# Softmax sums packed four to a bank, query projection spread over score tiles, and four waits moved

**Trace summary.** How to read it: one execution, slowest core, us unless ns; L and a number is a source line. 1 busy time by engine, 2 the same in 40 slices (tenths; PEclk the granted TensorE clock), 3 DMA queues, 4 the chain that set the end, 5 groups by cost and what they waited for, 6 DMA issues and landing times.

```text
span 1749.1 us, 23280 instructions; the slowest of 8 cores (1736.8 to 1749.1 us)
## 1 busy us (share of the span) xinstructions
PE 1684.1 (96%) x8501; PEld 825.9 (47%) x8648; DVE 643.8 (37%) x1110; ACT 414.9 (24%) x683; POOL 112.1 (6%) x215
## 2 busy tenths in 40 slices
PE   5899999999999999999999799999999999999897
PEld 2344555555555455555554444444444444444343
DVE  0263111111112366566666533432121211213477
ACT  0210010011011445566555422411101011010111
POOL 2100000000000000000000010011010110100000
PEclk9899999999999999999999899999999999999999
DMA  9975334444463855657755252446657484443722
GB/s 139 192 126 95 93 73 90 92 94 91 92 134 65 200 102 124 114 136 152 150 91 131 48 96 39 83 68 95 109 84 121 68 132 78 73 79 66 236 110 83
DMA packets 74061, 185.54 MB, mean 106 GB/s; under 512 B 9184, under 2 KB 38496, under 8 KB 67808
## 3 DMA queue, kind: packets, MB, share of 16 engines
q0 software_dynamic: 30384, 110.18, 39.4%
q1 hardware_dynamic: 43568, 73.87, 14.7%
HBM read 268.76 MB, written 25.43 MB: 168 GB/s over the span
## 4 chain that ended last, share of the span: by engine, by line
PE 93%; DMA 3%; issue 1%; DVE 1%; ACT 1%; POOL 0%; another core or an unknown queue 0%; DVEq 0%; ACTq 0%; POOLq 0%
PE ps L514 38%; PE ps L554 10%; PE ps L569 9%; PE ps L697 9%; PE ps L708 6%; PE ps L610 4%; PE ps L594 3%; PE ps L617 3%; PE ps L498 3%; PE ps L490 3%; DMA R_MG<-wBvg 2%; PE ps L480 2%; PE ps L562 2%; DMA R_XT<-wo 2%; PE ps L473 0%
## 5 line engine op out<-in xcount | busy, mean ns | idle before, releaser
L514 PE MATMUL ps<-R_XT,R_P 128*128 128x512 bf16 x3005 | 678.0, 380 | 14.1 <-DVE rden L1079 9.3
L514 PEld LDWEIGHTS ps<-R_XT,R_P 128*128 128x128 bf16 x3072 | 299.0, 98 | 364.9 <-issue 15.6
L809 ACT ACTIVATE R_P<-ps 128x512 bf16<-128x512 f32 (+1 forms) x320 | 173.7, 555 | 36.5 <-PE ps L594 21.2
L697 PE MATMUL ps<-R_Y,R_P 128*128 128x512 bf16 x752 | 167.4, 379 | 0.9
L554 PE MATMUL ps<-R_P,R_Y 128*128 128x384 bf16 x1024 | 167.7, 326 | 0.0
L569 PE MATMUL ps<-R_MG,R_P 128*128 128x512 bf16 x751 | 165.9, 379 | 0.9
L844 ACT ACTIVATE R_P<-ps 128x512 f32<-128x512 f32 x96 | 57.3, 597 | 418.4 <-PE ps L514 418.4
L1070 DVE TENSOR_TENSOR R_P<-R_P 128x512 bf16<-128x512 bf16 (+2 forms) x336 | 122.0, 374 | 60.1 <-ACT R_P L809 54.8
L1150 DVE TENSOR_TENSOR rden<-ps,R_P 128x512 f32<-128x512 f32 x32 | 22.1, 692 | 320.0 <-PE ps L697 320.0
L554 PEld LDWEIGHTS ps<-R_P,R_Y 128*128 128x128 bf16 x1024 | 100.2, 98 | 67.1
L697 PEld LDWEIGHTS ps<-R_Y,R_P 128*128 128x128 bf16 x768 | 75.1, 98 | 90.9 <-issue 0.5
(11 more groups left out here) (124 smaller groups left out, 1151.8 us busy)
## 6 DMA issues: line engine op xcount, KB each, us to landing
R_P<-wA POOLq DMA_DIRECT2D x96, 512.0 KB, 6.0
R_P<-xc POOLq DMA_DIRECT2D x8, 1536.0 KB, 14.2
R_P<-wbr POOLq DMA_DIRECT2D x48, 256.0 KB, 4.8
R_MG<-kT_scr SPq DMA_DIRECT2D x8, 1024.0 KB, 20.4
R_MG<-v_scr SPq DMA_DIRECT2D x8, 1024.0 KB, 21.3
kT_scr<-R_P SPq DMA_DIRECT2D x8, 768.0 KB, 4.1
v_scr<-R_P SPq DMA_DIRECT2D x16, 384.0 KB, 2.7
R_Y<-wA POOLq DMA_DIRECT2D x8, 512.0 KB, 18.7
```

Source lines behind the costliest of these rows:

```text
L514: i = h.matmul(PS[bank_of[0]][:, :], lhsT=ws[sl][:, kc, :], rhs=xT[:, kc, half * 512:(half + 1) * 512], start=kc == 0, stop=kc == 15)
L697: i = h.matmul(PS[b][:, :], lhsT=wbr_sb[fc % 2][br][:, kc, :], rhs=Y[:, br * 8 + kc, half * 512:(half + 1) * 512], start=kc == 0, stop=kc ...
L809: h.activation(out=pT[k % 8][:, 0:w], in_=PS[banks.of("s", hd, ui)][:, 0:w], func=AF.Exp, scale=SCALE_A).then_inc(act_exp.handle, act_exp. ...
```

**Old kernel.**

| | before |
|---|---|
| time of the profiled execution | 1750.64 us |
| its span, slowest core | 1749.1 us (cores 1736.8 to 1749.1) |
| granted clock, mean | 0.989 |
| TensorE busy | 1684.1 us, 96% |
| VectorE, ScalarE, GpSimd busy | 643.8, 414.9, 112.1 us |
| TensorE busy, 590 to 1230 us (attention) | 625.62 of 640 us |
| ScalarE busy there | 286.44 us |
| chain that ended last | TensorE 93%, transfers 3% |

**Computes.**

```python
proj = x @ w_in        # x: (2, 4096, 2048); q, k, v, z, u, v_g, z_g, q_c, z_c, gates
sel = top_k(q . mean(k_block), 3)            # past blocks of 256 keys, for every query
logits = [q . k over the 3 chosen blocks, q . k over the own block (causal)] * 128 ** -0.5
p = softmax(logits)                          # in float32
y_a = (p @ v) * silu(z_a)
...
merged = gates0 * (y_a @ w_branch_attn) + gates1 * (y_g @ w_branch_sgu) + gates2 * (y_c @ w_branch_mem)
out = layer_norm(2 ** 0.25 * x + merged @ w_out)
```

**Modification.** The sums with ones of four units become four matmuls with 32 columns of ones each, which write partitions 0 to 31, 32 to 63, 64 to 95 and 96 to 127 of bank 2, once in four units. At the end of a half VectorE copies the bank, and one float32 matmul with a matrix of 1/32 adds the four quarters and spreads them over all partitions. The semaphore for free buffers now counts groups of four. The unit of the diagonal tiles of the first half comes first instead of last. The second half of the next query projection goes to bank 3, one matmul a unit over 16 units, where it had stood in units 2 and 3. Outside attention: the last two steps of the first projection go tile by tile; small loads of SyncE wait for two more transfers; ScalarE loads its first table early; bank 3 moves to the end of the ring of memory attention; the fourth quarters of the first two output tiles come after their first three; and the norm's last two steps are split between VectorE and GpSimd, with three stores a tile.

```diff
-                  (half, None, [((g + i, 0), a + 128 * i, a + 128 * i + 128) for i in range(4)])]
+                  (half, g + 3, [((g + 3, r), a + 384, h1) for r in (1, 2, 3)])]
+        diagonal = (half, None, [((g + i, 0), a + 128 * i, a + 128 * i + 128) for i in range(4)])
+        units.insert(0 if half == 0 else len(units), diagonal)
...
+        O_ORDER = [(tt, q) for tt in range(2) for q in range(3)] + [(0, 3), (1, 3)] + [(tt, q) for tt in range(2, 8) for q in range(4)]
+        ALL8, SCORES, SIDE, PAIR = tuple(range(8)), (4, 5, 6, 7), (4, 5, 6, 7, 3), (6, 7)
...
+            for tt in range(8):
+                r = rr[tt % 6][:, 1408:2048]
+                e.wait_ge(act_ln, "n", tt, 0)
+                e.wait_ge(l_lng)
+                h.tensor_tensor(out=r, in0=r, in1=lng_b[:, 1408:2048], op=ALU.mult).then_inc(pool_o.handle, pool_o.up("g", tt))
+                e.wait_ge(pool_o, "g", tt)
+                e.wait_ge(l_lnb)
+                h.tensor_tensor(out=r, in0=r, in1=lnb_b[:, 1408:2048], op=ALU.add).then_inc(pool_o.handle, pool_o.up("y", tt))
...
-            e.wait_ge(l_vg[8])
+            e.wait_ge(l_vg[10])
...
-                for j in range(2):
-                    cs = slice(1024 * j, 1024 * j + 1024)
-                    e.wait_ge(dve_o, "y", tt, j)
+                for j in range(3):
+                    cs = (slice(0, 768), slice(768, 1408), slice(1408, 2048))[j]
+                    if j < 2:
+                        e.wait_ge(dve_o, "y", tt, j)
+                    else:
+                        e.wait_ge(pool_o, "y", tt)
...
-            for kc in range(16):
+            for kc in range(14):
                 e.wait_ge(l_xo[kc if kc < 2 else kc // 2 + 1])
                 e.wait_ge(l_vg[kc if kc < 2 else kc // 2 + 1])
                 for tt in range(8):
-                    i = h.matmul(PS[tt][:, :], lhsT=xT[:, kc, tt * 128:(tt + 1) * 128], rhs=wB[:, 0, kc, :], start=kc == 0, stop=kc == 15)
-                    if kc == 15:
-                        i.then_inc(pe_proj.handle, pe_proj.up("vg", tt, 0))
+                    h.matmul(PS[tt][:, :], lhsT=xT[:, kc, tt * 128:(tt + 1) * 128], rhs=wB[:, 0, kc, :], start=kc == 0, stop=False)
+            e.wait_ge(l_xo[8])
+            e.wait_ge(l_vg[8])
+            for tt in range(8):
+                for kc in (14, 15):
+                    i = h.matmul(PS[tt][:, :], lhsT=xT[:, kc, tt * 128:(tt + 1) * 128], rhs=wB[:, 0, kc, :], start=False, stop=kc == 15)
+                i.then_inc(pe_proj.handle, pe_proj.up("vg", tt, 0))
...
-                    banks.take(e, (2 + half,), ("d", hd, half), (dve_fin, hd, half, "r"))
                 e.wait_ge(dve_msk, hd, ui)
                 first, last = ui == FIRST[half], ui == LAST[half]
                 p, base = pT[(hd * NU + ui) % 8], 512 * half
                 c = 0
                 for n, ((kg, r), x0, x1) in enumerate(parts):
                     end = last and n == len(parts) - 1
-                    h.matmul(PS[half][:, x0 - base:x1 - base], lhsT=vh_sb[hd % 2][:, k_pos(kg, r), :], rhs=p[:, c:c + x1 - x0], start=first, stop=end)
+                    h.matmul(PS[half][:, x0 - base:x1 - base], lhsT=vh_sb[hd % 2][:, k_pos(kg, r), :], rhs=p[:, c:c + x1 - x0], start=first and n == 0, stop=end)
                     c += x1 - x0
-                if g is None:
-                    i = h.matmul(PS[2 + half][:, :], lhsT=onesb[:], rhs=p, start=first, stop=last)
-                else:
-                    c = 0
-                    for (kg, r), x0, x1 in parts:
-                        i = h.matmul(PS[2 + half][:, x0 - base:x1 - base], lhsT=onesb[:], rhs=p[:, c:c + x1 - x0], start=first, stop=False)
-                        c += x1 - x0
-                i.then_inc(pe_att.handle, pe_att.up("pv", hd, ui))
+                if ui % 4 == 3:
+                    sums(hd, ui // 4)
+
+            def sums(hd, four):
+
+                half = UNITS[4 * four][0]
+                first, last, base = 4 * four == FIRST[half], 4 * four + 3 == LAST[half], 512 * half
+                if first:
+                    banks.take(e, (2,), ("d", hd, half), (dve_fin, hd, half, "d"))
+                for n in range(4):
+                    for j in range(4):
+                        _, g, parts = UNITS[4 * four + j]
+                        if g is None and n == 0:
+                            x0, x1, c = base, base + 512, 0
+                        elif g is not None and n < len(parts):
+                            x0, x1, c = parts[n][1], parts[n][2], sum(b - a for _, a, b in parts[:n])
+                        else:
+                            continue
+                        p = pT[(hd * NU + 4 * four + j) % 8]
+                        i = h.matmul(PS[2][32 * j:32 * j + 32, x0 - base:x1 - base], lhsT=onesb[:, 0:32], rhs=p[:, c:c + x1 - x0],
+                                     start=first and n == 0, stop=last and (g is None or n == len(parts) - 1))
+                i.then_inc(pe_att.handle, pe_att.up("pv", hd, four))
+
+            def quarters(hd):
+
+                e.wait_ge(dve_c, "quart")
+                for half in (1, 0):
+                    e.wait_ge(dve_fin, hd, half, "d")
+                    b = banks.take(e, (2,) if half else (3,), ("den", hd, half), (dve_fin, hd, half, "r"))
+                    h.matmul(PS[b][:, :], lhsT=quart[:], rhs=dsb[half], start=True, stop=True).then_inc(pe_att.handle, pe_att.up("den", hd, half))
...
-                    if ui < LAG:
-                        proj(SCORES, *early, ui // 2, range(8 * (ui % 2), 8 * (ui % 2) + 8))
+                    if ui < 4:
+                        proj(SCORES, *early, 0, range(4 * ui, 4 * ui + 4))
+                    elif ui < 20:
+                        proj((3,), *early, 1, range(ui - 4, ui - 3))
...
+                quarters(hd)
...
+            for tt, q in O_ORDER:
+                e.wait_ge(l_wo[q][0])
+                e.wait_ge(l_wo[q][1])
+                e.wait_ge(dve_mrg, 15, 0 if tt < 4 else 1, "out")
+                b = banks.take(e, ALL8, ("o", tt, q), (dve_o, "r", tt, q))
+                for kc in range(16):
+                    i = h.matmul(PS[b][:, :], lhsT=merged[:, kc, tt * 128:(tt + 1) * 128], rhs=wo_kc(q, kc), start=kc == 0, stop=kc == 15)
+                i.then_inc(pe_o.handle, pe_o.up(tt, q))
...
+            e.wait_ge(dve_c, "ones")
+            h.activation(out=nmr[:, 0:1], in_=onesb[:, 0:1], func=AF.Gelu_apprx_tanh).then_inc(act_ln.handle, act_ln.up("table"))
...
-                        e.wait_ge(pe_att, "pv", (k - 8) // NU, (k - 8) % NU)
+                        e.wait_ge(pe_att, "pv", (k - 8) // NU, (k - 8) % NU // 4)
...
-                    if ui == 1 and nxt < 8:
+                    if ui == 3 and nxt < 8:
                         q_in(nxt)
-                    if ui == 1 and nxt == 8:
+                    if ui == 3 and nxt == 8:
...
+                for j in range(3):
+                    cs = (slice(1408, 2048), slice(0, 768), slice(768, 1408))[j]
...
+            h.memset(quart[:], 1.0 / 32.0).then_inc(dve_c.handle, dve_c.up("quart"))
...
+            def take_sums(hd, half):
+                e.wait_ge(pe_att, "pv", hd, LAST[half] // 4)
+                if hd >= 1:
+                    e.wait_ge(pe_att, "den", hd - 1, half)
+                h.tensor_copy(out=dsb[half], in_=PS[2][:, :]).then_inc(dve_fin.handle, dve_fin.up(hd, half, "d"))
+
             def finish(hd, half):
                 cs = slice(half * 512, half * 512 + 512)
-                e.wait_ge(pe_att, "pv", hd, LAST[half])
+                e.wait_ge(pe_att, "den", hd, half)
                 if half == 1:
                     e.wait_ge(dve_fin, hd, 0, "y")
                 elif hd >= 1:
                     e.wait_ge(dve_fin, hd - 1, 1, "y")
-                h.reciprocal(out=rden[:], in_=PS[2 + half][:, :]).then_inc(dve_fin.handle, dve_fin.up(hd, half, "r"))
+                h.reciprocal(out=rden[:], in_=PS[banks.of("den", hd, half)][:, :]).then_inc(dve_fin.handle, dve_fin.up(hd, half, "r"))
...
+                    if ui == LAST[0] + LAG:
+                        take_sums(hd, 0)
+                    if ui == 18 and nxt < 8:
                         q_in(nxt)
-                    if ui == 3 and nxt == 8:
+                    if ui == 18 and nxt == 8:
                         qc_in(0)
+                take_sums(hd, 1)
```

More of the change, by code:

```diff
@@ L89, in attention_units @@
                   (half, g + 2, [((g + 2, 2), a + 256, h1), ((g + 2, 3), a + 256, h1)]),
-                  (half, g + 3, [((g + 3, r), a + 384, h1) for r in (1, 2, 3)]),
-                  (half, None, [((g + i, 0), a + 128 * i, a + 128 * i + 128) for i in range(4)])]
+                  (half, g + 3, [((g + 3, r), a + 384, h1) for r in (1, 2, 3)])]
+        diagonal = (half, None, [((g + i, 0), a + 128 * i, a + 128 * i + 128) for i in range(4)])
+        units.insert(0 if half == 0 else len(units), diagonal)
     return units
@@ L157, in build @@
         kmt = sbt("kmt", [128, 8, 16], F32)
```

(43 more changed lines are left out.)

**Estimate beforehand.** TensorE was taken to bound the kernel: 1750 us less 13 (packed sums 16, minus 3 for ScalarE) and less 22 (waits and tail) gave 1715; it said 1717, range 1698 to 1738.

**Effect.** Run time stayed within half a per cent, down by 0.3%.

The kernel after takes 0.997 of the time before, with a 95% interval of 0.996 to 0.998: about 5 us of 1750. The profiled execution took 1748.75 us, its slowest core 1747.1 us (1749.1 before). Runs with one die at a lower clock are left out of the ratios; in the last two experiments the profile itself has such a die, and their stages are read from the other cores.

What follows compares the result with a forecast made beforehand.

Steps and rivals of the forecast that it cites:

- The tail after the last matmul began: End of the kernel: about 1 us shorter, as GpSimd takes 640 of 2,048 norm columns and ScalarE's first piece gets narrower.
- The new order of output tiles: Output projection: the 6.9 us wait for the output weights goes behind three more tiles.
- The packed sums: Attention: sums with ones, about 63 us (named as 361 matmuls), run four at once, giving about 16 us net.
- ScalarE as the new limit: Attention: exponentials (555 ns) become slower than a TensorE unit without projection work (about 0.5 us), taking back some 3 us.
- The wait for the reciprocal before memory attention: Before memory attention: the 9.3 us wait goes, since its bank comes last in the ring.
- The waits in the second half of the first projection: First projection, second half: of waits of 3.9 and 3.5 us, 5 us together come off.

Runs made afterwards that it cites:

- the last two experiments: Packed sums alone in the kernel before, ratio 0.9874; and the kernel after with VectorE alone in the norm and the query projection where it was, ratio 0.9801.

**Why the prediction was wrong, and where it was right.**

The forecast was 1717 us, 33 us less than before; the measured gain is about 5 us. The main cause is two new costs that it did not hold. GpSimd's share of the norm slows VectorE and with it the end of the kernel: the time from the last matmul's start to the end went from 13.0 to 26.4 us. The query projection, spread over more score tiles, makes TensorE wait at each head's start, about 12 us over the eight heads; the forecast had no term for it. With VectorE alone in the norm the kernel took 0.9918 of the time before instead of 0.997, with the query projection back in its old place 0.9892, and with both undone 0.9801 (its lowest time was 1720.39 us). That this last figure is near the forecast doesn't make the forecast's terms right: the tail, the output order and the first projection each came out otherwise, as told below.

**The tail after the last matmul began: forecast 1 us shorter, measured 13.4 us longer (13.0 to 26.4). This is the step of the sum that failed most.** It counted the 640 of 2,048 columns that move to GpSimd as a saving, left out what both engines do to each other, and did not ask whether VectorE keeps up with TensorE in the tiles before the last. The parts of the 13.4 us: VectorE reaches the last bank 10.2 us after the last matmul began instead of 0.5; its steps from there take 10.0 us instead of 9.1; and 6.1 us pass from its last step to the end instead of 3.3. VectorE's 768-wide multiplications and additions take 1,482 and 2,104 ns with GpSimd at work and 959 without. In the trace both end 0.81 us after the GpSimd step beside which they began, so they look held up until it is over rather than slowed in proportion; no run tests that apart. So a tile costs VectorE 14.13 us, against 13.8 of TensorE, and a backlog never drains; with VectorE alone in the norm a tile costs it 13.2 us, and the tail was 16.3 us. With GpSimd's two steps left out and all else kept (the last 640 columns then lack the norm's gain and bias), the tail was 12.3 us and the kernel took 0.9892 of the time before.

The Trainium skill, in "GPSIMD Engine Reference", section "Specifications", says that GpSimd's SBUF interfaces are shared with VectorE, with contention for VectorE instructions that have two SBUF inputs. The trace agrees: the two-input steps that run beside GpSimd's take 1.5 and 2.2 times as long. Whether a step with one input is spared no run here shows, since none ran beside GpSimd.

**The new order of output tiles, with the fourth quarters of the first two behind their first three: forecast 6.9 us for the wait for the output weights, right in the stage and partly lost in the tail.** The output projection went from 119.6 to 110.3 us on the slowest core, 2.4 us more than the wait: behind a wait of 6.9 us the granted clock had been 0.86 from 1634 to 1650 us, in the mean between its two levels of 1.2 and 2.4 GHz, and with the new order there is no wait and the clock is 1.00 from 1611 to 1720 us. On a core whose wait was 2.2 us the clock stayed at 1.00 and the stage took 112.7 us. But the new order completes the first tile only with the seventh quarter, and VectorE starts with a backlog. With VectorE alone in the norm (13.2 us a tile) it still takes the last bank 3.8 us after the last matmul began, and the tail is 16.3 us; so the new order gives 9.3 us and takes 3.3 back. With the natural order and the split kept, the tail is 20.3.

**The packed sums: right, and of the right size.** Forecast were 63 us of sums before, 16 for streaming, 17 for entering and leaving the packed form, 14 for the float32 matmuls that add the four quarters, so 16 us net, less 3 for ScalarE. (The 361 recorded matmuls that it named leave out the 16 of the diagonal units, which have a line of their own; the 63 us come from the columns and hold.) The group of four took 0.42 us instead of 0.86, and the float32 matmuls 0.86 us each, 13.8 us in all. With the packed sums and their unit order alone in the kernel before, attention got shorter by about 17 us, of which 5.2 to 5.6 were a shorter wait for the reciprocal: about 12 us for the packing, where 13 were forecast. By the measured prices, 80 groups at 0.42 us and 13.8 us for the float32 matmuls, it would be 15 to 16 us, an estimate. Some 1.3 to 2.9 us of the difference are new short waits for VectorE (its mixing step 1.3 to 1.7 us, the masked exponentials up to 1.2); the rest is open. The Trainium skill, in "FP8 and Floating Point Precision", section "TensorE Precision Notes", gives four passes for a float32 matmul; the trace agrees, with 0.86 us against 0.22 for bf16.

**ScalarE as the new limit: forecast 3 us, at most 1.3 us measured, and the spread query projection, put at nothing, cost about 12.** Waits for exponentials, or for the masking step behind them, were 1.3 us or less on every core of the kernel after, with the projection back in its place and with the packed sums alone. Instead the spread projection left four matmuls instead of eight between score units, so that the copy that frees its bank, and VectorE's mixing step, came too late: 5.8, 5.3 and 0.8 us (the last for the last head's copy), about 12 us over the heads. It also brought the first value matmul closer to the first score: 7.9 us before (591.8 to 599.7), 5.8 us after if its wait is taken off (589.4 to 600.6, less 5.4). So on three cores TensorE waited for the transfer of the first head's values, the slowest core among them, whose stage took 7 us more than that of the cores without this wait: 5.4 us for the wait, and a granted clock of 0.76 from 600 to 610 us behind it, where a core without it has 1.00. With the projection in its old place the stage took 525.2 us instead of 537.0, and the eight cores lie within 1.4 us.

**The wait for the reciprocal before memory attention: forecast 9.3 us saved, since its bank now comes last in the ring of banks; right, but not all of it the ring's doing.** The wait is gone. With the packed sums alone, and the ring as before, it was already down to 3.7 to 4.1 us, so the new ring is worth these 4 us beside them.

**The waits in the second half of the first projection: forecast 5 us, less than half measured.** The start of attention moved from 591.8 to 589.4 us on the slowest core, and by 1.2 us in the mean of the eight. The 3.5 us wait for ScalarE is gone, but TensorE then waits for the same transfers: 6.1 us in the second half instead of 3.9.

**What to carry to other kernels.**

Before work is moved to GpSimd, look at what VectorE does at that time: a step with two SBUF inputs took VectorE up to 2.2 times as long here, and where VectorE's time for a tile is near TensorE's, a few per cent decide whether a backlog drains. Work placed between two uses of a bank is also the time in which the bank gets empty; when it is spread out or made thinner, count again which copy must be done before the next use. A change with many parts is judged by stage and by core: here more than half of the slowest core's gain, and the larger of the two losses, lay in stages that its largest part did not touch.

**What the runs showed of the hardware that was not expected.**

GpSimd's vector steps near the end also lengthen the close of the program. From VectorE's last step to the end of the span it takes 6.1 to 6.2 us on every core in the three kernels that have them, the kernel after among them, and 2.9 to 3.6 us in the kernel before and the four without them, the one with three stores a tile among them. SyncE's own wait at the close tells the same (queue's waits on core 3, 1700 us to the end; the kernel after, then the one without GpSimd's steps):

```profile
SPq L1244 <- PEq L1244: 2.9, 1, 2.9
```

```profile
SPq L1236 <- PEq L1236: 0.2, 1, 0.2
```

What happens in these 2.8 us the trace doesn't show, so the mechanism stays open.

Four matmuls with 32 columns of weights each run at once, at a small cost: the timeline has them pass in 0.33 us, where one full matmul takes 0.22, and there are 0.09 us more ahead of the first, 0.42 us for the group.
